# Weight casts of one FFN issued as GpSimd transfers from DRAM to DRAM, and placement tables for three mixers

**Profile.** How to read it: one execution, slowest core, us unless ns; L and a number is a source line. 1 busy time by engine, 2 the same in 40 slices (tenths; PEclk the granted TensorE clock), 3 DMA queues, 4 the chain that set the end, 5 groups by cost and what they waited for, 6 DMA issues and landing times.

```text
span 4797.5 us, 75538 instructions; the slowest of 8 cores (4771.2 to 4797.5 us)
## 1 busy us (share of the span) xinstructions
PE 4509.4 (94%) x21968; PEld 2058.0 (43%) x22408; DVE 3053.0 (64%) x5089; ACT 2025.2 (42%) x4273; POOL 502.2 (10%) x989
## 2 busy tenths in 40 slices
PE   7987868999999999999999999999999999999889
PEld 3433323444444444444444444444444444444434
DVE  3257654757667476675757667585766758576763
ACT  5645564544444454544433333333333333333341
POOL 0010101110011110011010011111001110100110
PEclk8998989999999999999999999999999999999999
DMA  8976767877978878898865556556556665655534
GB/s 257 283 213 206 212 207 231 252 233 235 265 225 262 237 228 259 246 274 233 253 197 166 177 179 192 172 178 171 166 174 183 193 167 180 170 164 165 160 105 155
DMA packets 586144, 986.86 MB, mean 206 GB/s; under 512 B 259752, under 2 KB 368528, under 8 KB 585744
## 3 DMA queue, kind: packets, MB, share of 16 engines
q1 hardware_dynamic: 585744, 982.01, 68.9%
HBM read 810.94 MB, written 114.29 MB: 193 GB/s over the span
## 4 chain that ended last, share of the span: by engine, by line
PE 69%; DVE 9%; issue 8%; DMA 6%; ACT 5%; SPq 2%; POOL 1%; DVEq 0%; ACTq 0%; POOLq 0%
PE ps L497 20%; PE ps L509 19%; PE ps L540 8%; PE ps L567 7%; PE ps L706 4%; PE ps L552 4%; PE ps L527 3%; DVE mf L1047 2%; DMA st<-ffn_w_down 2%; DMA xnt<-xb 2%; DMA st<-w_in 1%; DVE t L987 1%; DMA st<-ffn_w_gu 1%; DVE x L1010 1%; ACT st L800 1%
## 5 line engine op out<-in xcount | busy, mean ns | idle before, releaser
L497 PE MATMUL ps<-xnt,fw 128*128 128x512 bf16 x5472 | 1344.4, 386 | 128.4 <-DVE t L987 92.1
L509 PE MATMUL ps<-xnt,fw 128*128 128x512 bf16 x5524 | 1331.3, 381 | 5.8 <-issue 0.2
L497 PEld LDWEIGHTS ps<-xnt,fw 128*128 128x128 bf16 x5632 | 542.8, 99 | 786.2 <-issue 188.5
L987 DVE SCALAR_TENSOR_TENSOR t<-t,ps 128x512 f32<-128x512 f32 x704 | 481.2, 684 | 618.8 <-ACT t L760 618.2
L760 ACT ACTIVATE t<-ps 128x512 f32<-128x512 f32 x704 | 416.6, 595 | 1030.9 <-PE ps L497 991.0
L509 PEld LDWEIGHTS ps<-xnt,fw 128*128 128x128 bf16 x5632 | 554.4, 98 | 676.4 <-issue 21.1
L540 PE MATMUL ps<-fw,ht 128*128 128x512 bf16 x2918 | 657.7, 382 | 6.5 <-DVE t L987 3.2
L1047 DVE SCALAR_TENSOR_TENSOR mf<-cin,par,mf 128x512 f32<-128x512 bf16 x960 | 661.4, 744 | 0.0
L993 DVE TENSOR_TENSOR ht<-t,ps 128x512 bf16<-128x512 f32 x682 | 468.8, 687 | 151.0 <-PE ps L509 106.8
L540 PEld LDWEIGHTS ps<-fw,ht 128*128 128x128 bf16 x2976 | 291.9, 98 | 365.9 <-issue 29.0
L1285 POOL TENSOR_SCALAR sm<-sm 128x1 f32<-128x1 f32 x256 | 72.7, 284 | 3097.1 <-ACT xnt L830 1770.9
(11 more groups left out here) (161 smaller groups left out, 3780.7 us busy)
## 6 DMA issues: line engine op xcount, KB each, us to landing
fw<-scr_gu SPq DMA_DIRECT2D x646, 512.0 KB, 5.5
fw<-scr_dn SPq DMA_DIRECT2D x290, 512.0 KB, 4.3
st<-ffn_w_gu SPq DMA_DIRECT2D x160, 512.0 KB, 8.2
st<-ffn_w_down SPq DMA_DIRECT2D x76, 512.0 KB, 8.1
scr_gu<-st SPq DMA_DIRECT2D x52, 512.0 KB, 6.3
mw<-scr_w SPq DMA_DIRECT2D x48, 512.0 KB, 3.9
scr_gu<-fw SPq DMA_DIRECT2D x36, 512.0 KB, 7.3
x<-x SPq DMA_DIRECT2D x32, 512.0 KB, 10.0
```

The lines of the kernel that those rows point to most:

```text
L497: ins = pe.matmul(bank(bg), w[:, kc * 256 + (j % 2) * 128:kc * 256 + (j % 2) * 128 + 128], xnt[:, kc, :], start=kc == 0, stop=kc == 7)
L509: ins = pe.matmul(bank(bg + 1), w[:, kc * 256 + (j % 2) * 128:kc * 256 + (j % 2) * 128 + 128], xnt[:, kc, :], start=kc == 0, stop=kc == 7)
L987: dve.scalar_tensor_tensor(tt, tt, 1.0, bank(fbank(f) + 2 * (j % 2)), ALU.add, ALU.mult).then_inc(s.q, 1)
```

**Timings so far.**

| what | value |
|---|---|
| time, median of 3 runs | 5088.82 us (4794.38 to 5119.11) |
| the profiled execution: time / span of the slowest core | 4799.06 us / 4797.5 us |
| spans of the 8 cores | 4771.2 to 4797.5 us, granted clock 0.980 to 0.983 |
| busy: PE, DVE, ACT, POOL | 94%, 64%, 42%, 10% |
| chain that ended last | PE 69%, DVE 9%, issue 8%, DMA 6%, ACT 5%, POOL 1% |

**Task.**

```python
for l in range(2):
    x = x + 0.5 * rms(swiglu(rms(x, ffn1_pre_g[l]), ffn1_w_gu[l], ffn1_w_down[l]), ffn1_post_g[l])
    proj = rms(x, mix_pre_g[l]) @ w_in[l]                # 1792 columns for three mixers
    y = concat[rms(lru(proj)), rms(window_attention(proj)), rms(conformer_conv(proj))]
    x = x + rms(y @ w_out[l], mix_post_g[l])             # conformer_conv: 31 taps on 256 channels
    x = x + 0.5 * rms(swiglu(rms(x, ffn2_pre_g[l]), ffn2_w_gu[l], ffn2_w_down[l]), ffn2_post_g[l])
# w_gu is 1024 x 5632, w_down is 2816 x 1024, all inputs float32
```

**Change tried.** The casts of `gu2` and `dn2` of layer 0 leave ScalarE and the staging buffers. GpSimd issues 88 transfers, float32 in DRAM to bf16 in the scratch, three for a `gu2` slab and two (or one) for a `dn2` slab, four in every five units from unit 46 to unit 115; job 2 then loads its slabs from the scratch like any later job. These transfers carry no gain, so for the passes 0 to 7 the row scaling ahead of the second FFN also multiplies by `ffn2_pre_g`, kept in a staging buffer, and the background casts have one buffer of result in place of two. For mixers 0, 1 and 15 a table (`PLACE`) says at which unit each step stands, and a table (`TAPN`) how many taps each step takes; the steps of mixer 0 now lie 2 to 33 units behind the start of job 1 (3 to 32 before).

```diff
+PLACE = {0: [2, 2, 2, 3, 3, 4, 4, 4, 5, 6, 6, 6, 6, 6, 6, 6, 7, 8, 9, 11, 13, ...], 1: [...], 15: [4, 4, 4, 5, 5, 6, 6, 7, ...]}
+BASE = {0: UN[2, 0], 1: UN[3, 0], 15: UN[LANE[14, 2], 0]}
 def MU(k, s):
-    if k == 0:
-        return UN[2, 0] + 3 + (s * 29) // LAST_SLOT
-    if k == 1:
-        return UN[3, 0] + 2 + (s * 30) // LAST_SLOT
-    if k == 15:
-        return UN[LANE[14, 2], 0] + 5 + (s * 27) // LAST_SLOT
+    if k in PLACE:
+        return BASE[k] + PLACE[k][s]
     return UN[LANE[k - 1, 2], 0] + 5 + s
...
-for key in [(nm, 0, 0) for nm in MKEYS[7:]] + [("gu2", 0, s) for s in range(N_EARLY)]:
+for key in [(nm, 0, 0) for nm in MKEYS[7:]]:
     _cv.append((UN[2, 0] + 3 + (5 * _b) // 2, 2, key, "bg", _b))
     _b += 1
-for r in range(2 * NU + N_EARLY, 3 * NU):
-    _cv.append((slab_end(r - NRING) + 1, 0, slab_key(r), "in", r))
...
+GU_PARTS = ((0, 3), (3, 6), (6, 8))
+DIRECT = [("gu2", 0, _s) for _s in range(NJ)] + [("dn2", 0, _s) for _s in range(12)]
+DIRECT_PARTS = {key: 3 if key[0] == "gu2" else 1 if key[2] % 6 == 5 else 2 for key in DIRECT}
...
+    DIRECT_AT[46 + (4 * _i) // 5].append((_key, _h))
...
+TAPN = {0: {3: 7, 4: 6, 5: 6, 6: 2, 7: 0, 8: 5, 9: 0, 10: 7, ...}, 1: {3: 4, 4: 4, 5: 1, 6: 0, 7: 5, ...},
+        2 to 14: {the counts of before}, 15: {3: 7, 4: 4, 5: 4, 6: 3, 7: 3, ...}}
...
-            return ST[2 + dst % 2][:].bitcast(BF16)
+            return ST[2][:].bitcast(BF16)
...
-                if kind == "bg" and i > 1 and CV[i - 2][2] == "bg":
-                    wait_stored(act, i - 2)
+                if kind == "bg" and CV[i - 1][2] == "bg":
+                    wait_stored(act, i - 1)
...
+                if stage == 3 and p < 8:
+                    dve.wait_ge(s.g2, 16)
+                    dve.scalar_tensor_tensor(XB[i % 2][:], xrow(p, t), sm(8 + i % 8), G2[:], ALU.mult,
+                                             ALU.mult).then_inc(s.pxb, 1)
+                else:
+                    dve.tensor_scalar(XB[i % 2][:], xrow(p, t), sm(8 + i % 8), None, ALU.mult).then_inc(s.pxb, 1)
...
+            def cast_in_dram(key, h):
+                nm, l, x = key
+                e = DIRECT.index(key)
+                if h == 0 and e >= 6:
+                    pool.wait_ge(s.direct[e % 6], 16 * DIRECT_SUM[DIRECT[e - 6]])
+                if nm == "gu2":
+                    k0, k1 = GU_PARTS[h]
+                    c0 = (x % 2) * DFF + (x // 2) * 256
+                    src = dr["ffn2_w_gu"][l].rearrange("(k p) c -> p k c", p=128)[:, k0:k1, c0:c0 + 256]
+                    out = scr[key][:, k0 * 256:k1 * 256].rearrange("p (k c) -> p k c", c=256)
+                else:
+                    hh, q = divmod(x, 6)
+                    src = dr["ffn2_w_down"][l].rearrange("(j p) c -> p j c", p=128)[
+                        :, 4 * q + 2 * h:4 * q + 2 * h + 2, hh * 512:hh * 512 + 512]
+                    out = scr[key][:, h * 1024:(h + 1) * 1024].rearrange("p (j c) -> p j c", c=512)
+                pool.dma_start(out, src).then_inc(s.direct[e % 6], 16)
...
                 for k, sl in MIX_AT[n]:
                     mixer(k, sl)
+                for key, h in DIRECT_AT[n]:
+                    cast_in_dram(key, h)
                 for it in PSQ_AT[n]:
...
+                    if key in DIRECT_PARTS:
+                        sp.wait_ge(s.direct[DIRECT.index(key) % 6], 16 * DIRECT_SUM[key])
+                    else:
+                        wait_stored(sp, CV_OF[key])
...
+                if n == UN[2, 4]:
+                    sp.wait_ge(s.cast, last_in + 1)
+                    vec(G2, "ffn2_pre_g", 0, s.g2)
```

More of the change, by code:

```diff
@@ L113 @@
 LAST_SLOT = 62
+PLACE = {0: [2, 2, 2, 3, 3, 4, 4, 4, 5, 6, 6, 6, 6, 6, 6, 6, 7, 8, 9, 11, 13, 13, 14, 14, 15, 15, 15, 15, 16, 16, 18, 19, 19, 20, 20, 21, 21, 22, 22, 23, 23, 24, 24, 25, 25, 26, 27, 27, 27, 27, 27, 28, 29, 29, 29, 29, 29, 30, 30, 30, 30, 31, 33], 1: [2, 2, 2, 2, 2, 4, 5, 5, 5, 5, 5, 5, 5, 5, 5, 5, 6, 7, 9, 11, 11, 12, 13, 13, 14, 14, 14, 15, 15, 15, 15, 16, 16, 17, 18, 19, 20, 20, 21, 21, 22, 22, 23, 23, 23, 24, 24, 25, 25, 25, 25, 25, 25, 27, 27, 27, 27, 28, 28, 28, 33, 34, 35], 15: [4, 4, 4, 5, 5, 6, 6, 7, 7, 7, 8, 8, 9, 9, 10, 12, 12, 13, 13, 13, 13, 14, 14, 15, 15, 15, 16, 16, 17, 17, 18, 19, 19, 20, 20, 21, 21, 22, 22, 22, 22, 22, 23, 23, 24, 24, 25, 25, 25, 26, 26, 27, 27, 27, 27, 27, 28, 28, 29, 29, 29, 29, 30]}
+BASE = {0: UN[2, 0], 1: UN[3, 0], 15: UN[LANE[14, 2], 0]}
 def MU(k, s):
-    if k == 0:
-        return UN[2, 0] + 3 + (s * 29) // LAST_SLOT
-    if k == 1:
-        return UN[3, 0] + 2 + (s * 30) // LAST_SLOT
-    if k == 15:
-        return UN[LANE[14, 2], 0] + 5 + (s * 27) // LAST_SLOT
+    if k in PLACE:
+        return BASE[k] + PLACE[k][s]
     return UN[LANE[k - 1, 2], 0] + 5 + s
@@ L189 @@
     _cv.append((24 + 5 * e, 1, (nm, 0, 0), "mx", e))
-N_EARLY = 8
 _b = 0
-for key in [(nm, 0, 0) for nm in MKEYS[7:]] + [("gu2", 0, s) for s in range(N_EARLY)]:
+for key in [(nm, 0, 0) for nm in MKEYS[7:]]:
     _cv.append((UN[2, 0] + 3 + (5 * _b) // 2, 2, key, "bg", _b))
     _b += 1
-for r in range(2 * NU + N_EARLY, 3 * NU):
-    _cv.append((slab_end(r - NRING) + 1, 0, slab_key(r), "in", r))
 _u = UN[4, 0] + 3
@@ L224 @@
     _held[PIECES[i]] = i
+GU_PARTS = ((0, 3), (3, 6), (6, 8))
+DIRECT = [("gu2", 0, _s) for _s in range(NJ)] + [("dn2", 0, _s) for _s in range(12)]
+DIRECT_PARTS = {key: 3 if key[0] == "gu2" else 1 if key[2] % 6 == 5 else 2 for key in DIRECT}
+DIRECT_SUM = {}
+for _e, _key in enumerate(DIRECT):
+    DIRECT_SUM[_key] = DIRECT_PARTS[_key] + (DIRECT_SUM[DIRECT[_e - 6]] if _e >= 6 else 0)
+DIRECT_AT = table()
+for _i, (_key, _h) in enumerate((key, h) for key in DIRECT for h in range(DIRECT_PARTS[key])):
+    DIRECT_AT[46 + (4 * _i) // 5].append((_key, _h))
 NEXT_OF = {}
@@ L258 @@
         FWL_AT[slab_end(r - NRING) + 1].append(r)
+TAPN = {0: {3: 7, 4: 6, 5: 6, 6: 2, 7: 0, 8: 5, 9: 0, 10: 7, 11: 0, 12: 0, 13: 1, 14: 3, 15: 3, 16: 2, 17: 6, 18: 5, 19: 1, 20: 3, 21: 0, 22: 2, 23: 4}, 1: {3: 4, 4: 4, 5: 1, 6: 0, 7: 5, 8: 2, 9: 1, 10: 0, 11: 8, 12: 2, 13: 8, 14: 5, 15: 1, 16: 4, 17: 3, 18: 4, 19: 4, 20: 0, 21: 2, 22: 3, 23: 2}, 2: {3: 4, 4: 4, 5: 2, 6: 3, 7: 3, 8: 3, 9: 2, 10: 3, 11: 3, 12: 3, 13: 3, 14: 3, 15: 3, 16: 3, 17: 3, 18: 3, 19: 3, 20: 3, 21: 3, 22: 3, 23: 3}, 3: {3: 4, 4: 4, 5: 2, 6: 3, 7: 3, 8: 3, 9: 2, 10: 3, 11: 3, 12: 3, 13: 3, 14: 3, 15: 3, 16: 3, 17: 3, 18: 3, 19: 3, 20: 3, 21: 3, 22: 3, 23: 3}, 4: {3: 4, 4: 4, 5: 2, 6: 3, 7: 3, 8: 3, 9: 2, 10: 3, 11: 3, 12: 3, 13: 3, 14: 3, 15: 3, 16: 3, 17: 3, 18: 3, 19: 3, 20: 3, 21: 3, 22: 3, 23: 3}, 5: {3: 4, 4: 4, 5: 2, 6: 3, 7: 3, 8: 3, 9: 2, 10: 3, 11: 3, 12: 3, 13: 3, 14: 3, 15: 3, 16: 3, 17: 3, 18: 3, 19: 3, 20: 3, 21: 3, 22: 3, 23: 3}, 6: {3: 4, 4: 4, 5: 2, 6: 3, 7: 3, 8: 3, 9: 2, 10: 3, 11: 3, 12: 3, 13: 3, 14: 3, 15: 3, 16: 3, 17: 3, 18: 3, 19: 3, 20: 3, 21: 3, 22: 3, 23: 3}, 7: {3: 4, 4: 4, 5: 2, 6: 3, 7: 3, 8: 3, 9: 2, 10: 3, 11: 3, 12: 3, 13: 3, 14: 3, 15: 3, 16: 3, 17: 3, 18: 3, 19: 3, 20: 3, 21: 3, 22: 3, 23: 3}, 8: {3: 4, 4: 4, 5: 2, 6: 3, 7: 3, 8: 3, 9: 2, 10: 3, 11: 3, 12: 3, 13: 3, 14: 3, 15: 3, 16: 3, 17: 3, 18: 3, 19: 3, 20: 3, 21: 3, 22: 3, 23: 3}, 9: {3: 4, 4: 4, 5: 2, 6: 3, 7: 3, 8: 3, 9: 2, 10: 3, 11: 3, 12: 3, 13: 3, 14: 3, 15: 3, 16: 3, 17: 3, 18: 3, 19: 3, 20: 3, 21: 3, 22: 3, 23: 3}, 10: {3: 4, 4: 4, 5: 2, 6: 3, 7: 3, 8: 3, 9: 2, 10: 3, 11: 3, 12: 3, 13: 3, 14: 3, 15: 3, 16: 3, 17: 3, 18: 3, 19: 3, 20: 3, 21: 3, 22: 3, 23: 3}, 11: {3: 4, 4: 4, 5: 2, 6: 3, 7: 3, 8: 3, 9: 2, 10: 3, 11: 3, 12: 3, 13: 3, 14: 3, 15: 3, 16: 3, 17: 3, 18: 3, 19: 3, 20: 3, 21: 3, 22: 3, 23: 3}, 12: {3: 4, 4: 4, 5: 2, 6: 3, 7: 3, 8: 3, 9: 2, 10: 3, 11: 3, 12: 3, 13: 3, 14: 3, 15: 3, 16: 3, 17: 3, 18: 3, 19: 3, 20: 3, 21: 3, 22: 3, 23: 3}, 13: {3: 4, 4: 4, 5: 2, 6: 3, 7: 3, 8: 3, 9: 2, 10: 3, 11: 3, 12: 3, 13: 3, 14: 3, 15: 3, 16: 3, 17: 3, 18: 3, 19: 3, 20: 3, 21: 3, 22: 3, 23: 3}, 14: {3: 4, 4: 4, 5: 2, 6: 3, 7: 3, 8: 3, 9: 2, 10: 3, 11: 3, 12: 3, 13: 3, 14: 3, 15: 3, 16: 3, 17: 3, 18: 3, 19: 3, 20: 3, 21: 3, 22: 3, 23: 3}, 15: {3: 7, 4: 4, 5: 4, 6: 3, 7: 3, 8: 3, 9: 2, 10: 3, 11: 4, 12: 3, 13: 3, 14: 4, 15: 3, 16: 2, 17: 2, 18: 3, 19: 0, 20: 3, 21: 2, 22: 3, 23: 2}}
@@ L260 @@
 TAPS = {}
[L261 to L267, removed]
+for _k in range(NP):
+    _i = 0
+    for _s, _n in sorted(TAPN[_k].items()):
+        TAPS[_k, _s] = [divmod(i, 2)[::-1] for i in range(_i, min(62, _i + _n))]
+        _i += _n
 NTAP = sum(len(v) for v in TAPS.values())
@@ L275, in build @@
 def build():
-    assert NTAP == 62, NTAP
+    assert NTAP == 62 * NP, NTAP
     nc = bass.Bass("TRN2", target_bir_lowering=False, dynamic_dma_scratch_size=512)
@@ L283, in build @@
            for c in CV}
+    for c in DIRECT:
+        scr[c] = nc.dram_tensor(f"scr_{c[0]}_{c[1]}_{c[2]}", [128, 2048], BF16, kind="Internal").ap()
     with ExitStack() as es:
@@ L333, in build @@
         PROW = X[2][0:NROW, 1, 0:256].rearrange("p (l c) -> p l c", l=2)
+        G2 = ST[3]
```

(23 more changed lines are left out.)

**Forecast.** The prediction took TensorE to bound the kernel almost everywhere, but in job 2 to wait for VectorE's gating product and ScalarE's exponentials. It summed 4797 - 38 - 20 + 10 to about 4750 us, between 4700 and 4830.

**Effect.** New time over old: 1.0042, so close to no change.

The changed kernel takes 4818.74 us against 4794.78 us before (medians of 16 runs each). The ratio is 1.0042, 95% interval 1.0023 to 1.0061: slower by 0.4%.

A forecast was written before the change was run, and what follows sets the result against it.

The forecast's parts named there:

- The ScalarE casts of job 2 go, and 180 us shrink by 35 to 40 us.: Job 2, 540 to 720 us: without ScalarE's casts and waits TensorE reaches about 85%, saving 35 to 40 us.
- the share that I had guessed: Job 2: TensorE about 85% busy after the change, against 122.7 us of 180 before.
- VectorE became the nearer limit, as said: VectorE, busy 46.5 of 60 us at 540 us and 49.9 at 360 us, soon becomes the limit.
- The tables give another 20 us.: Jobs 1, 3 and the last but one: moved taps and steps and a recovering clock gain another 20 us.
- my list: The jobs counted for the tables' 20 us: 1, 3 and the last but one.
- I take off 10 us: Cost of 88 GpSimd transfers with unpriced issue time, the gain in 32 row scalings and more DMA traffic: 10 us together.
- the way to the other side: Units 46 to 115: transfers delay roots, VectorE and TensorE stall; 2 us each gives about 4930 us; no separate chance given.
- More DMA traffic ahead of unit 68.: Ahead of unit 68, DMA share already 0.76 to 0.81: added traffic counted within the 10 us taken off.
- The extra multiplication by the gain: 32 row scalings get a third operand: about 10 us of VectorE work spread out, within the 10 us taken off.

The follow-up runs named there:

- with pacing: Changed kernel with 2048 bytes for descriptors, GpSimd also waiting before a unit's transfers for TensorE's gate matmuls two or more units back: 4756.88 us, ratio 0.9931.

**Why the prediction was wrong.**

I forecast 4750 us, a gain of about 1%, in a range of 4700 to 4830 with 75% on "within 2%". The kernel came out at 4818.74 us, 0.42% slower than before (1.0023 to 1.0061): inside the range, on the other side of no change.

The main cause: 88 casting transfers hold GpSimd, which walks its work in order and also makes every inverse root, and load DMA engines that are nearly full. Each transfer is issued only after the one ahead of it has landed, 0.30 us behind the landing or later in all 696 cases, and VectorE's wait for the root at the end of job 0 grows from 0.2 us at most to 31 to 33 us. With the placement tables already in, they cost 99.1 us up to the start of job 2 (594.6 us against 495.5 us with the tables alone) and give back 37.4 us in job 2 (194.7 against 232.1 us). (On the kernel without the tables they cost 79.0 us up to there.) Of the 99.1 us, 52.6 us go when the transfers get room for descriptors of 2048 bytes per partition instead of 512 (542.0 us), and a further 44.3 us when they also move only two fifths of their bytes (497.7 us). How these 44.3 us divide between slower transfers of others and GpSimd's remaining stands is open.

**"The ScalarE casts of job 2 go, and 180 us shrink by 35 to 40 us."** Right, in size too: with the transfers alone job 2 took 213.0 us instead of 250.7, 37.7 us less, and on top of the tables 37.4 us less. The close match is partly luck: job 2 is longer than the 540 to 720 us that I took for it (it starts at 521.7 us and takes 250.7 us). But the share that I had guessed, 85% for TensorE, is near: 156.1 us of 180 from 600 to 780 us, 87%. VectorE became the nearer limit, as said: from 660 to 720 us it is busy 54.76 us of 60, and what TensorE waits for most in job 2 is VectorE's gate product (11.5 us, core 5), while its wait for the exponentials fell from 12.3 to 2.8 us.

**"The tables give another 20 us."** Mis-sized on the low side. With the tables alone the kernel took 4743.4 us against 4782.6 to 4794.2 us, some 44 us less, from jobs 1 (24 us), 2 (19 us) and the last but one (6 us); the median core's profiled span is 60 us shorter. Job 2, where mixer 1 runs, was not in my list, which had job 3 instead (2 us). The gains do not add up either: by the start of job 2 the tables are worth 26.2 us on the kernel before (495.5 against 521.7 us) but 6.1 us beside the transfers (594.6 against 600.7 us). No row says how much of TensorE's waiting a better placement takes out, and I put a round number where only a range was to be had.

**"I take off 10 us" for the transfers.** This is the step that failed. The sum put no price on the issue, since no row had one, and treated "no price known" as nearly free. It cost about 99 us up to the start of job 2, so the two gains were outweighed and the sign came out wrong. I had named the mechanism as the way to the other side (each transfer holds GpSimd, the roots come late, VectorE and TensorE stall in order) and priced it at 2 us of exposed delay a transfer; it was 1.1 us (99.1 / 88). The sum could have asked how often: `46 + (4 * _i) // 5` in the diff gives five transfers in four units (not four in every five units, as the description of the change has it), and four units take 4 x 3685.2 / 26 / 34 = 16.7 us in the jobs behind. With 3.4 us to a transfer at the least that is 17 us of GpSimd, and with the 5.6 to 6.0 us that they took on average in job 1 it is 28 to 30 us. So GpSimd falls behind there, and transfers stand ahead of the roots at the job's end. At the end of job 0 it is their place that does it: GpSimd waits 113.7 us, until 263 us, for the input of a root, with the transfers of units 55 to 67 behind it (core 5), and then has to bring 16 of them, 5.0 us apart, through between the last roots. One root waited 33 us behind six of them.

What made it 3.4 to 13 us a transfer: not the issue itself, which is busy for 0.74 us with 512 and with 2048 bytes of room. The Trainium skill says, in Perfetto Trace Analysis, DMA Instruction — SWDGE (GPSIMD), that such a transfer's time in the profile is that of making its descriptors, and that the DMA engines may start on them before they are all written when there are more than the buffer holds. The trace agrees with the first part: 742 ns of busy time while the transfer lands 3 to 14 us after its issue; the second part no run here shows. The rest is the time for which GpSimd stands until an earlier transfer has landed: with 512 bytes the one directly ahead, with 2048 bytes the third ahead for the `gu2` transfers. With four times the room it falls from 216.7 to 57.5 us for the same 54 issues.

A second rule of the Trainium skill was a candidate: SBUF — State Buffer, in its section SBUF: two separate sides, warns that VectorE in a two-port mode locks GpSimd out of writing descriptors. It isn't the cause of the hole at 295 to 324 us, since VectorE ran nothing for 33 us there and the issues still stood 3 to 10 us apart.

**"More DMA traffic ahead of unit 68."** Named, and sized too small. The row that I went by had a DMA share of 0.76 to 0.81, but the first 12 transfers fell on a stretch where it was 0.87 to 0.94 before the change (60 to 200 us, core 5). The queues on the page after the change (packets, MB, share of 16 engines' span):

```profile
q1 hardware_dynamic: 555488, 943.73, 65.6%
q0 software_dynamic: 29568, 17.31, 3.1%
```

The transfers' own queue takes 3.1 / 17.31 = 0.18% of the span per MB, the main one 65.6 / 943.73 = 0.07%, so per MB their packets took 2.6 times as long. The 17.31 MB are the bf16 bytes written; twice as many are read, and the packets are small (585 bytes on average against 1.7 KB), so this isn't the price of the cast alone. Keeping them out of the first 150 us moved the loss to the end of job 0 and left the start of job 2 where it was (540.6 against 542.0 us).

**The extra multiplication by the gain** on VectorE (I had put it at about 10 us of work, spread out). The trace after the change has its price (ns of one, least, median and most; core 5), above the plain scaling:

```profile
L1039 DVE SCALAR_TENSOR_TENSOR xb<-x,sm,st x32: 1274/1283/1287, 570.3 to 2511.4; 128x1024 bf16<-128x1024 f32 x32
L1042 DVE TENSOR_SCALAR xb<-x,sm x160: 736/750/764, 12.5 to 4681.8; 128x1024 bf16<-128x1024 f32 x160
```

That is 32 x (1283 - 750) ns = 17 us of VectorE's work and not 10. It has no part in the loss up to the start of job 2 beyond its first four scalings (from 557 us on), and nothing in jobs 3 to 28 can be put down to it with certainty: they take 3688.1 us after and 3685.2 before, but 3677.4 with the tables alone. The difference of 8 to 11 us lies in jobs 3 to 12; where it comes from is open, and it wasn't tried.

**What to carry to other kernels.**

A casting transfer from GpSimd isn't free because its busy time is short: read the distance between issues in a row, multiply by how many stand ahead of the next small operation that others wait for, and compare the rate with the pace of the program. Look also at what has landed when the next one is issued: here it was always the transfer directly ahead. If the engine stands between issues, give the descriptors more room before taking the change as lost; here that turned +0.4% into -0.7% (0.9931, 0.9910 to 0.9952, with pacing). Smaller transfers with the small room were not tried. And measure the parts of a mixed change alone: the placement tables gained 0.9% (one execution), and the transfers beside them cost it all and more.

**What the runs showed of the hardware.**

With 512 bytes per partition for descriptors, issues of transfers of 128 to 256 KB (as bf16) were 3.38 us apart at the least, and every one of 696 came 0.30 us or more after the landing of the transfer directly ahead. With 2048 bytes they ran 0.67 us apart for some four of them and then stood 3 to 9 us when the DMA engines were full, until the third transfer ahead had landed (all 104 stands of over 1 us ahead of a `gu2` transfer). The busy time of an issue was 0.74 us in both. The packets of these DRAM to DRAM casts (1 to 2 KB pieces in, 512 B to 1 KB out) took 2.6 times as long per MB written as those of the kernel's other transfers per MB. A row scaling of 128 x 1024 took 0.75 us with one factor and 1.28 us with a second one from SBUF.
